# VectorE multiplies every second gathered key page itself, from page pair 5 on

## The chip, the cores and the metric

The kernel runs on 8 cores of one Trainium2 chip. All cores run the same program on their own slice: a block of 128 prompt tokens and one of the eight samples each. The metric is device time in microseconds (us) of the slowest core. Engine names are those of the profile: PE (TensorE, matrix products), DVE (VectorE), ACT (ScalarE), POOL (GpSimd), SP (the DMA queue that loads weights and stores results).

## What is computed

One inference step of a decoder layer that has two branches side by side: differential attention and a gated DeltaNet. For the part that is changed here only the decode attention of the sample matters. Each sample has 4096 past tokens in a paged cache of 32 pages; their keys are gathered through a page table, and the query is multiplied with every key:

```python
past_k = cache_k[l][page_table].reshape(n_dec, past_len, A_HEADS, A_HD)
s = jnp.einsum('nqhmd,nkhmd->nhmqk', q, k).astype(jnp.float32) * (A_DH ** -0.5)
p = jax.nn.softmax(jnp.where(mask, s, -jnp.inf), axis=-1)
```

With one query token per sample this is, for each key, an elementwise product with the query and sums over groups of 64. The prompt's DeltaNet branch needs, among other things, the inverse of 64 x 64 triangular systems, and the projections `h @ w_in` run on PE throughout.

## The kernel before

The order of the instructions of each engine is written out by hand; semaphores tie the engines together, and each engine works strictly in its own order, so an instruction that waits holds up all behind it.

**The pages.** Two pages make one gather: `GATHERS` = 16 gathers g = 0 to 15 (called page 0 to page 15 below), each a 128 x 1024 tile in one of the two slots of the ring `pages` (`PAGE_RING` = 2, slot g % 2). POOL issues the gathers (an indirect DMA, line 472), so that page g + 2 can only be fetched when page g has been used. POOL then multiplies a page with the query `qB`, which is spread over all partitions (line 493), into the buffer that `products(g)` names: `prod`, or for odd g below `PAIRED` = 9 the second buffer `t2s`. DVE sums each product over groups of 64 into `sc` (line 1052, `scores(g)`), and counts it in `page_red`. POOL counts its products in `page_mul`; DVE's reduce waits for that, and POOL's product waits for `page_red`, so that the buffer is free.

**What stands around it.** On POOL, `score(0)` to `score(3)` come first, then eight instructions that split weights, then `score(4)` to `score(15)` one after the other, then the first gather of the value cache. On DVE the reduces of pages 4 to 15 are placed inside the inversion: `invert(j)`, j = 0 to 30, is a chain of two dependent instructions per step (lines 1100 and 1101), and `SCORE_STEPS` = (10, 12, 14, 15, 17, 18, 20, 21, 23, 24, 26, 28) says before which step page 4, 5, ... 15 is reduced. Step 30 signals `x_inv`.

**Who waits for it.** SP sends the inverse to DRAM and reads it back in another layout (`xd_dram`, lines 402 to 405), and DVE transposes it (line 1134). On PE the value tiles 0 to 5 and a part of 6 need nothing of this; then PE waits for `qk_done`, which DVE gives after step 30 (line 1126, then line 1429's matmuls), does the rest of value tile 6 and three of eight parts of tile 7, and then needs the transposed inverse for the first `lift`.

The helper `link` lets DVE wait for its own preceding instruction.

Of the kernel before, what the change touches and what calls it, by code (L numbers as in the profile page):

```python
# [26 lines left out]
ALU = mybir.AluOpType  # L27
# [13 lines left out]
DH = 64  # L41
NPAGE = 32
TPR = 2
ROWS_PER_PAGE = P // TPR
GATHERS = NPAGE // TPR
PAGE_RING = 2
SCORED = 4
PAIRED = 9
# [43 lines left out]
def _program(nc, a, ctx):  # L92
    def sb(name, shape, dt=F32):
        return ctx.enter_context(nc.sbuf_tensor(name, shape, dt))
# [6 lines left out]
    s = Semaphores()  # L101
# [19 lines left out]
    def once(name):  # L121

        return next((s[group], names.index(name) + 1) for group, names in ONCE.items() if name in names)
# [22 lines left out]
    pages = sb("pages", [P, PAGE_RING, TPR * W])  # L146
    prod = sb("prod", [P, TPR * W])
# [10 lines left out]
    sc = sb("sc", [P, NPAGE + 1, 2 * AH])  # L158
    pr = sb("pr", [P, NPAGE + 1, 2 * AH])
    qB = sb("qB", [P, W])  # L160
# [24 lines left out]
    def const(name):  # L185
        at = sum(n for _, n in LAYOUT[:[name for name, _ in LAYOUT].index(name)])
        return cst[:, at:at + dict(LAYOUT)[name]]
# [29 lines left out]
    t2f = t2s[:].rearrange("p e n -> p (e n)")  # L217
# [74 lines left out]
    def each(ap, n):  # L292

        return ap.unsqueeze(1).to_broadcast([ap.shape[0], n, ap.shape[1]])
# [3 lines left out]

    def products(g):

        return t2f if g % 2 and g < PAIRED else prod[:]

    def PT_bank(h, g):

# [150 lines left out]
    def _(po):  # L455
        link = Link(po, s["p_"])
# [11 lines left out]
        def gather(name, g, freed, count):  # L468

            if count:  # L470
                po.wait_ge(s[freed], count)
            nc.gpsimd.indirect_dma_start(  # L472
                pages[:, g % PAGE_RING, :], None, a[name],
                bass.IndirectOffsetOnAxis(ap=ridx[:, g:g + 1], axis=0)).then_inc(s[f"page_in{g % PAGE_RING}"], 16)
# [8 lines left out]

        def score(g):

            po.wait_ge(s[f"page_in{g % PAGE_RING}"], 16 * (g // PAGE_RING + 1))
            if g >= 2:
                po.wait_ge(s["page_red"], g - 1 if g < PAIRED else g)
            else:
                po.wait_ge(*once("qB_ready"))  # L490
            if g == 1:
                po.wait_ge(*once("q2_done"))
            nc.gpsimd.tensor_tensor(products(g).rearrange("p (a n) -> p a n", a=TPR), pages[:, g % PAGE_RING, :].rearrange("p (a n) -> p a n", a=TPR),  # L493
                                    each(qB[:], TPR), ALU.mult).then_inc(s["page_mul"], 1)
            if g + PAGE_RING < GATHERS:
                gather("cache_k", g + PAGE_RING, "page_mul", g + 1)

        def mask(c):

# [14 lines left out]
        for g in range(SCORED):  # L514
            score(g)
        for k in range(KD):
            weights_lo(po, nc.gpsimd, AV, k)
        for g in range(SCORED, GATHERS):
            score(g)
        gather("cache_v", 0, "page_mul", GATHERS - PAGE_RING + 1)  # L520
        for k in range(KD):
            weights_lo(po, nc.gpsimd, AK, k)

# [7 lines left out]
        g = PAGE_RING  # L531
# [345 lines left out]
    def _(dve):  # L877
        link = Link(dve, s["v_"])
        V = nc.vector
# [168 lines left out]
        V.tensor_copy(egB, ps[:, 6, 96:100]).then_inc(s["egB_evac"], 1)  # L1048

        def scores(g):  # L1050
            dve.wait_ge(s["page_mul"], g + 1)
            V.tensor_reduce(sc[:, TPR * g:TPR * g + TPR, :].rearrange("p a e -> p (a e)"), products(g).rearrange("p (e d) -> p e d", d=DH),  # L1052
                            AX_X, ALU.add).then_inc(s["page_red"], 1)

        def key_norms(c):
# [22 lines left out]
        for c in range(NT):  # L1078
# [5 lines left out]
            if c == 4:  # L1084
                query_silu()
        conv(4)
        scores(0)

        def invert_start():
# [19 lines left out]
        for j in range(31):  # L1109
            if j == 1:  # L1110
                conv(5)
                scores(1)
            if j == 3:
                scores(2)
            if j == 4:
                conv(6)
                scores(3)
            if j == 9:
                conv(7)
            if j in SCORE_STEPS:  # L1120
                scores(SCORED + SCORE_STEPS.index(j))
            invert(j)
# [15 lines left out]
        for G in range(2):  # L1138
            e = slice(16 * G, 16 * G + 16)
# [218 lines left out]
    def _(pe):  # L1358
# [74 lines left out]
        def egB_read(_):  # L1433
            pe.wait_ge(s["egB_evac"], 1)
# [550 lines left out]
```

## Time and profile before

| | |
|---|---|
| median of 3 runs | 537.77 us (536.65 to 539.52) |
| the profiled execution | 537.37 us, its slowest core (5) spans 535.8 us |
| spans of the eight cores | 523.9 to 535.8 us |
| busy share of the span on core 5 | PE 83%, DVE 55%, POOL 41%, ACT 36% |
| mean granted TensorE clock on core 5 | 0.936 |

A busy share is an average over stages that have different limits. Which engine sets the pace of a stage is read from the chain of waits (followed back from the last instruction) and from the timeline of each engine in that stretch: in a timeline row the bracket at the end tells how long the engine was idle before the row, and what it had been waiting for. All rows below are of core 5. Between the end of the core's span and the profiled execution's own time lie 1.6 us.

### The profile page before, as it was taken

To read this page: it belongs to the slowest core of one execution; us is meant where nothing else is said; L and a number is where in the kernel's file an instruction comes from. 1 tells how busy PE (TensorE), PEld (TensorE's weight loads), DVE (VectorE), ACT (ScalarE), POOL (GpSimd) and SP (SyncE) were. 2 spreads that over 40 slices of the span, in tenths; PEclk is the share of its full clock that TensorE was granted. 3 is DMA by queue.
4 is the path that set the end of the run, shared out by engine and by line. 5 is a ranking of instruction groups with operands and counts; after the bars stand their busy time and mean duration, and the time that the engine had idled before them with its cause. 6 is when DMAs were issued, how large, how long until landed. Compare 5 with 4: busy or idle time off the path is not lost.

```text
span 535.8 us, 10068 instructions; the slowest of 8 cores (523.9 to 535.8 us)
## 1 busy us (share of the span) xinstructions
PE 447.2 (83%) x3643; PEld 317.4 (59%) x3643; DVE 292.9 (55%) x537; ACT 190.4 (36%) x375; POOL 217.5 (41%) x162
## 2 busy tenths in 40 slices
PE   0999899698999379942978999999685777998997
PEld 0777665577886247832657888886441354456454
DVE  2972577347877777655300786564182756776121
ACT  3930443464411424410374132114232445563010
POOL 0001001674752387874053224347393647565000
PEclk9999999998999879985987999999886979899999
DMA  7761016731141163433232303444518767735001
GB/s 178 238 196 59 23 33 188 213 124 17 17 122 40 46 150 119 119 118 118 42 74 78 106 1 119 139 138 143 135 61 174 206 189 232 265 106 198 35 2 41
DMA packets 32816, 61.62 MB, mean 115 GB/s; under 512 B 11640, under 2 KB 12032, under 8 KB 32384
## 3 DMA queue, kind: packets, MB, share of 16 engines
q1 hardware_dynamic: 28160, 44.20, 29.0%
q0 software_dynamic: 4608, 16.78, 10.0%
q8 instruction: 30, 0.49, 0.4%
q14 instruction: 18, 0.15, 0.1%
HBM read 58.31 MB, written 2.67 MB: 114 GB/s over the span
## 4 chain that ended last, share of the span: by engine, by line
PE 52%; DMA 13%; POOL 10%; DVE 10%; issue 8%; ACT 4%; SPq 2%; DVEq 0%; ACTq 0%; POOLq 0%
PE ps L1378 23%; DMA wraw<-in_w_chunks 7%; POOL prod L493 5%; PE ps L1371 4%; POOL wlo L349 4%; PE ps L1867 3%; PE ps L1846 3%; DVE sc L1052 3%; PE ps L1401 2%; PE ps L1529 2%; SPq L360 2%; DMA big<-in_xT 2%; DMA pages<-in_cache_v,ridx 2%; PE ps L1514 2%; PE ps L1672 1%
## 5 line engine op out<-in xcount | busy, mean ns | idle before, releaser
L349 POOL TENSOR_TENSOR wlo<-wraw,whi 128x512 fp32r<-128x512 f32 x72 | 99.3, 1407 | 78.7 <-ACT whi L585 78.6
L1378 PE MATMUL ps<-whi,xhi 128*128 128x512 f32 x176 | 81.3, 462 | 9.9 <-POOL wlo L349 9.9
L460 POOL TENSOR_TENSOR sm<-sm,half 128x8 f32<-128x8 f32 (+3 forms) x18 | 22.9, 1276 | 121.8 <-DVE sm L914 69.3
L1378 PE MATMUL ps<-wlo,xhi 128*128 128x512 f32 x176 | 71.5, 406 | 0.0
L1378 PE MATMUL ps<-whi,xlo 128*128 128x512 f32 x176 | 71.3, 405 | 0.0
L1378 PE MATMUL ps<-xhi,whi 128*128 128x512 f32 x128 | 54.2, 424 | 8.1 <-DVE wlo L349 8.1
L1371 PE MATMUL ps<-wraw,xcol 128*1 128x128 f32 x768 | 39.3, 282 | 25.8 <-DMA wraw<-in_w_chunks 24.9
L585 ACT ACTIVATE whi<-wraw 128x512 fp32r<-128x512 f32 x72 | 42.5, 626 | 46.0 <-PE ps L1371 45.8
L1378 PEld LDWEIGHTS ps<-whi,xhi 128*128 128x128 f32 x176 | 34.4, 195 | 31.0 <-issue 27.0
L1378 PE MATMUL ps<-xhi,wlo 128*128 128x512 f32 x128 | 51.4, 402 | 0.0
L1378 PE MATMUL ps<-xlo,whi 128*128 128x512 f32 x128 | 51.2, 400 | 0.0
L1371 PEld LDWEIGHTS ps<-wraw,xcol 128*1 128x1 f32 x768 | 11.1, 81 | 62.1 <-issue 60.8
L1378 PEld LDWEIGHTS ps<-wlo,xhi 128*128 128x128 f32 x176 | 34.5, 196 | 8.3
L1378 PEld LDWEIGHTS ps<-whi,xlo 128*128 128x128 f32 x176 | 34.8, 198 | 4.2 <-issue 0.2
L896 DVE SCALAR_TENSOR_TENSOR big<-vmem,cst,big 128x1024 f32<-128x1024 f32 x24 | 32.5, 1353 | 7.9 <-ACT utail L608 6.1
L1378 PEld LDWEIGHTS ps<-xhi,whi 128*128 128x128 f32 x128 | 25.0, 195 | 15.7 <-issue 11.3
L493 POOL TENSOR_TENSOR prod<-pages,qB 128x1024 f32<-128x1024 f32 x12 | 29.6, 2465 | 7.4 <-DVE sc L1052 7.2
L1165 DVE SCALAR_TENSOR_TENSOR t2s<-ps,egn,big 128x128 f32<-128x128 f32 x32 | 9.0, 344 | 39.2 <-PE ps L1642 39.2
L1378 PEld LDWEIGHTS ps<-xlo,whi 128*128 128x128 f32 x128 | 24.9, 194 | 5.7
L1378 PEld LDWEIGHTS ps<-xhi,wlo 128*128 128x128 f32 x128 | 25.0, 195 | 4.4
L472 POOL DMA_INDIRECT pages<-in_cache_v,ridx x16 | 15.7, 984 | 27.0 <-PE ps L1672 23.9
L1430 PE MATMUL ps<-cst,gb 128*128 128x128 f32 x72 | 10.6, 294 | 18.1 <-DVE sm L1129 17.7
(358 smaller groups left out, 814.8 us busy)
## 6 DMA issues: line engine op xcount, KB each, us to landing
wraw<-in_w_chunks SPq DMA_DIRECT2D x96, 256.0 KB, 4.0
big<-in_xT SPq DMA_DIRECT2D x8, 512.0 KB, 8.9
big<-in_w_out SPq DMA_DIRECT2D x2, 2048.0 KB, 9.9
big<-in_w_up_b SPq DMA_DIRECT2D x1, 2048.0 KB, 10.4
xmem<-in_w_up_a SPq DMA_DIRECT2D x1, 2048.0 KB, 10.9
ld_dram<-big SPq DMA_DIRECT2D x32, 16.0 KB, 1.5
kwork<-ld_dram SPq DMA_DIRECT2D x1, 512.0 KB, 4.1
xd_dram<-kwork SPq DMA_DIRECT2D x1, 512.0 KB, 3.1
```

The costliest lines, as they stand in the source:

```text
L349: ops.tensor_tensor(wlo[:, k, :], raw(n, k), whi[:, k, :].bitcast(F32), ALU.subtract).then_inc(s[lo_signal(n)[0]], 1)
L360: sp.dma_start(dst, src).then_inc(s[name], 16)
L460: return nc.gpsimd.tensor_tensor(dst, src, n, ALU.pow).then_inc(signalled(signal), 1)
L472: nc.gpsimd.indirect_dma_start(pages[:, g % PAGE_RING, :], None, a[name], bass.IndirectOffsetOnAxis(ap=ridx[:, g:g + 1], axis=0)).then_inc ...
L493: nc.gpsimd.tensor_tensor(products(g).rearrange("p (a n) -> p a n", a=TPR), pages[:, g % PAGE_RING, :].rearrange("p (a n) -> p a n", a=TPR ...
L585: nc.scalar.activation(whi[:, k, :], raw(n, k), ACT.Copy).then_inc(s["whi_ready"], 1)
L896: ins = V.scalar_tensor_tensor(yv, ub[:, f % 2, tap:tap + SEQ], convw[:, AH + f, tap:tap + 1], yv, ALU.mult, ALU.add)
L1052: V.tensor_reduce(sc[:, TPR * g:TPR * g + TPR, :].rearrange("p a e -> p (a e)"), products(g).rearrange("p (e d) -> p e d", d=DH), AX_X, AL ...
L1371: ins = T.matmul(ps[32 * g:32 * g + 1, 7, 0:HD], xcol[:, k:k + 1], raw(n, k)[:, g * HD:(g + 1) * HD], start=(k == 0), stop=(k == KD - 1), ...
L1378: ins = T.matmul(dst, left[u], right[v], start=first and i == 0, stop=last and i == 2, **more)
L1846: ins = T.matmul(bank((2, 0)[m] + i), src[:, k, :], w[:, k, i, :], start=(k == 0), stop=(k == AH - 1))
L1867: ins = T.matmul(bank(i), yT[:, k * P:(k + 1) * P], wout[:, k, i * W:(i + 1) * W], start=(k == 0), stop=(k == KD - 1))
```

## The change

From page 5 on, DVE multiplies the odd pages (5, 7, 9, 11, 13, 15) with the query itself, in place in the ring slot, and reduces the slot. POOL multiplies only the even pages. Gathers stay with POOL, in the old order; the slot of an odd page is free when DVE has reduced it, so that the gather of page g + 2 for odd g from 5 on waits for `page_red` in place of `page_mul`. The counts of `page_mul` are adapted, page 6 takes `t2s`, and the first value gather waits for the product of page 14.

```diff
     def products(g):
-        return t2f if g % 2 and g < PAIRED else prod[:]
+        return t2f if g % 2 and g < SCORED or g % 4 == 2 and SCORED < g < PAIRED else prod[:]
+
+    def by_dve(g):
+        return g % 2 == 1 and g > SCORED
...
         def score(g):
+            if by_dve(g):
+                if g + PAGE_RING < GATHERS:
+                    gather("cache_k", g + PAGE_RING, "page_red", g + 1)
+                return
             po.wait_ge(s[f"page_in{g % PAGE_RING}"], 16 * (g // PAGE_RING + 1))
             if g >= 2:
-                po.wait_ge(s["page_red"], g - 1 if g < PAIRED else g)
+                po.wait_ge(s["page_red"], g - 1)
...
             if g + PAGE_RING < GATHERS:
-                gather("cache_k", g + PAGE_RING, "page_mul", g + 1)
+                gather("cache_k", g + PAGE_RING, "page_mul", g + 1 if g < SCORED else (g + SCORED) // 2 + 1)
...
-        gather("cache_v", 0, "page_mul", GATHERS - PAGE_RING + 1)
+        gather("cache_v", 0, "page_mul", (GATHERS + SCORED) // 2)
...
         def scores(g):
-            dve.wait_ge(s["page_mul"], g + 1)
-            V.tensor_reduce(sc[:, TPR * g:TPR * g + TPR, :].rearrange("p a e -> p (a e)"), products(g).rearrange("p (e d) -> p e d", d=DH),
+            if by_dve(g):
+                page = pages[:, g % PAGE_RING, :]
+                dve.wait_ge(s[f"page_in{g % PAGE_RING}"], 16 * (g // PAGE_RING + 1))
+                link(V.tensor_tensor(page.rearrange("p (a n) -> p a n", a=TPR), page.rearrange("p (a n) -> p a n", a=TPR), each(qB[:], TPR), ALU.mult))
+            else:
+                page = products(g)
+                dve.wait_ge(s["page_mul"], g + 1 if g < SCORED else (g + SCORED) // 2 + 1)
+            V.tensor_reduce(sc[:, TPR * g:TPR * g + TPR, :].rearrange("p a e -> p (a e)"), page.rearrange("p (e d) -> p e d", d=DH),
                             AX_X, ALU.add).then_inc(s["page_red"], 1)
```

POOL, from the weight split to the product of page 6, before (`page_in0` and `page_in1` say that a page has landed in slot 0 or 1):

```order
L349 TENSOR_TENSOR wlo<-wraw,whi 128x512 [waits whi_ready] x8
L493 TENSOR_TENSOR prod<-pages,qB 128x1024 [waits page_in0,page_red]
L472 DMA pages<-in_cache_k,ridx 128x1024 [waits page_mul]
L493 TENSOR_TENSOR t2s<-pages,qB 128x1024 [waits page_in1,page_red]
L472 DMA pages<-in_cache_k,ridx 128x1024 [waits page_mul]
L493 TENSOR_TENSOR prod<-pages,qB 128x1024 [waits page_in0,page_red]
```

and the same place now:

```order
L353 TENSOR_TENSOR wlo<-wraw,whi 128x512 [waits whi_ready] x8
L501 TENSOR_TENSOR prod<-pages,qB 128x1024 [waits page_in0,page_red]
L476 DMA pages<-in_cache_k,ridx 128x1024 [waits page_mul]
L476 DMA pages<-in_cache_k,ridx 128x1024 [waits page_red]
L501 TENSOR_TENSOR t2s<-pages,qB 128x1024 [waits page_in0,page_red]
```

The product of page 5 is gone from POOL; the gather of page 7 (fourth row) now waits for DVE's reduce of page 5, and stands ahead of the product of page 6.

DVE, pages 5 and 6 with the inversion steps around them (j = 11 to 13), before:

```order
L1101 TENSOR_TENSOR kwork<-kwork,ps 128x20x12 [waits v_]
L1052 TENSOR_REDUCE sc<-t2s 128x16 [waits v_,page_mul]
L1100 TENSOR_TENSOR ps<-ps,kwork 128x247
L1101 TENSOR_TENSOR kwork<-kwork,ps 128x19x13 [waits v_]
L1100 TENSOR_TENSOR ps<-ps,kwork 128x252 [waits v_]
L1101 TENSOR_TENSOR kwork<-kwork,ps 128x18x14 [waits v_]
L1052 TENSOR_REDUCE sc<-prod 128x16 [waits v_,page_mul]
```

and now:

```order
L1115 TENSOR_TENSOR kwork<-kwork,ps 128x20x12 [waits v_]
L1062 TENSOR_TENSOR pages<-pages,qB 128x1024 [waits v_,page_in1]
L1066 TENSOR_REDUCE sc<-pages 128x16 [waits v_]
L1114 TENSOR_TENSOR ps<-ps,kwork 128x247
L1115 TENSOR_TENSOR kwork<-kwork,ps 128x19x13 [waits v_]
L1114 TENSOR_TENSOR ps<-ps,kwork 128x252 [waits v_]
L1115 TENSOR_TENSOR kwork<-kwork,ps 128x18x14 [waits v_]
L1066 TENSOR_REDUCE sc<-t2s 128x16 [waits v_,page_mul]
```

DVE has one more instruction, the product, ahead of the reduce of page 5, which waits for the page itself and no longer for POOL. The reduce of page 6 still waits for POOL's product.

## Rows read from the trace of the kernel before

**Rows 1.** The page, chain that ended last: share of the span by line.

```profile
PE ps L1378 23%; DMA wraw<-in_w_chunks 7%; POOL prod L493 5%; PE ps L1371 4%; POOL wlo L349 4%; PE ps L1867 3%; PE ps L1846 3%; DVE sc L1052 3%; PE ps L1401 2%; PE ps L1529 2%; SPq L360 2%; DMA big<-in_xT 2%; DMA pages<-in_cache_v,ridx 2%; PE ps L1514 2%; PE ps L1672 1%
```

**Rows 2.** Timeline of PE: start us, us, engine line op, [idle before <-releaser].

```profile
251.40 2.05 PE L1430 MATMUL ps<-cst,gb 128*128 128x128 f32 x8 [17.75 <-DVE sm L1129]
...
261.97 0.18 PE L1588 MATMUL ps<-kwork,big 32*32 32x32 f32 x1 [0.41 <-DVE pages L1134]
```

**Rows 3.** Chain that ended last, in order of time, 190 to 300 us: start, us, what.

```profile
250.28 3.12 DMA xd_dram<-kwork
...
255.19 5.30 DMA kwork<-xd_dram
...
260.58 1.26 DVE pages L1134
```

**Rows 4.** Timeline of POOL, pages 4 to 15: gathers (L472) and products (L493).

```profile
201.85 1.16 POOL L472 DMA_INDIRECT pages<-in_cache_k,ridx  x1 [0.77 <-POOL prod L493]
...
206.21 0.98 POOL L472 DMA_INDIRECT pages<-in_cache_k,ridx  x1 [0.77 <-POOL t2s L493]
207.21 2.40 POOL L493 TENSOR_TENSOR prod<-pages,qB 128x1024 f32<-128x1024 f32 x1
...
235.83 0.99 POOL L472 DMA_INDIRECT pages<-in_cache_k,ridx  x1 [1.19 <-issue]
...
244.78 2.34 POOL L493 TENSOR_TENSOR prod<-pages,qB 128x1024 f32<-128x1024 f32 x1 [1.47 <-DVE sc L1052]
247.27 0.98 POOL L472 DMA_INDIRECT pages<-in_cache_v,ridx  x1
```

**Rows 5.** Timeline of DVE, pages 4 to 15: reduces (L1052) and inversion steps (L1100, L1101).

```profile
203.47 1.22 DVE L1052 TENSOR_REDUCE sc<-prod 128x16 f32<-128x1024 f32 x1 [0.17 <-DVE kwork L1101]
204.61 0.40 DVE L1100 TENSOR_TENSOR ps<-ps,kwork 128x231 f32<-128x231 f32 x1
...
206.71 1.22 DVE L1052 TENSOR_REDUCE sc<-t2s 128x16 f32<-128x1024 f32 x1 [0.17 <-DVE kwork L1101]
...
211.14 0.42 DVE L1100 TENSOR_TENSOR ps<-ps,kwork 128x255 f32<-128x255 f32 x1
211.67 0.42 DVE L1101 TENSOR_TENSOR kwork<-kwork,ps 128x255 f32<-128x255 f32 x1
213.89 1.22 DVE L1052 TENSOR_REDUCE sc<-t2s 128x16 f32<-128x1024 f32 x1 [1.80 <-POOL t2s L493]
...
236.34 0.35 DVE L1101 TENSOR_TENSOR kwork<-kwork,ps 128x192 f32<-128x192 f32 x1
...
244.56 0.30 DVE L1100 TENSOR_TENSOR ps<-ps,kwork 128x135 f32<-128x135 f32 x1
...
245.75 0.27 DVE L1101 TENSOR_TENSOR kwork<-kwork,ps 128x112 f32<-128x112 f32 x1
247.23 1.22 DVE L1052 TENSOR_REDUCE sc<-prod 128x16 f32<-128x1024 f32 x1 [1.21 <-POOL prod L493]
```

**Rows 6.** The instructions of line 969: duration ns min/median/max, starts, form.

```profile
L969 DVE TENSOR_TENSOR vmem<-vmem x7: 1218/1223/1226, 16.3 to 36.3; 128x1024 f32<-128x1024 f32 x7
```

**Rows 7.** Timeline of POOL, a value gather that PE releases.

```profile
369.72 1.01 POOL L472 DMA_INDIRECT pages<-in_cache_v,ridx  x1 [0.78 <-PE ps L1672]
```

**Rows 8.** Line 472's gathers, issue to landing: ten of 200 to 246 us; all 32.

```profile
DMA to landing us min/median/max: 4.4/4.5/4.6
...
DMA to landing us min/median/max: 4.0/4.5/8.3
```

**Rows 9.** Timeline of ACT: its first instruction behind the wait for page 8's reduce.

```profile
229.96 0.28 ACT L740 ACTIVATE t2s<-ps 128x128 f32<-128x128 f32 x1 [3.15 <-PE ps L1401]
```

**Rows 10.** Timeline near 144 and 151 us: DVE and POOL at the same time.

```profile
143.87 2.38 POOL L493 TENSOR_TENSOR prod<-pages,qB 128x1024 f32<-128x1024 f32 x1
144.03 2.23 DVE L1066 TENSOR_TENSOR mk<-mk,rk 128x4 f32<-128x4 f32 x1
...
151.30 1.69 POOL L472 DMA_INDIRECT pages<-in_cache_k,ridx  x1 [0.79 <-POOL t2s L493]
```

## The prediction

> **What bounds the kernel now.** I read the chain that ended last first, then the timelines of the engines it passes through in the stretch that the diff touches. The chain gives POOL's page products 5% of the span and DVE's reduces 3% [rows 1]: the pages are on the path that sets the end, although neither engine is full over the whole run. PE's timeline says what this costs: it stands idle for 17.75 us until 251.40, waiting for a small DVE instruction right behind the last inversion step [rows 2]. From there everything hangs on the end of that loop: the inverse leaves for DRAM at 250.28, comes back by 260.5, is transposed on DVE at 260.58 [rows 3], and PE, which meanwhile does what is left of its value tiles, waits for that transpose for another 0.41 us at 261.97 [rows 2]. So both ways on from the loop start at its end, and a microsecond there is a microsecond of the kernel.
>
> Inside the loop the pace is POOL's. A gather starts 0.77 us after the product that frees its slot, takes 0.98, the next product follows at once and takes 2.40 [rows 4]: 4.17 us a page, 8.35 a pair. DVE waits for POOL ahead of its reduces, 1.80 us at page 7 and still 1.21 at page 15 [rows 5]. The reduce of page 5 ends at 206.71 + 1.22 = 207.93, that of page 15 at 247.23 + 1.22 = 248.45 [rows 5]: 40.52 us for five pairs.
>
> **The change part by part.** Removed: six products from POOL, some 2.4 us each. If nothing else happened, POOL would be far ahead of DVE. Added to DVE: six products of 128 x 1024 f32 with both inputs in SBUF. The same form on the same engine takes 1.22 us [rows 6]; I take 1.23, and 0.10 for the `link` between it and the reduce, the distance of the two linked instructions of an inversion step (0.42 us long, 0.53 apart [rows 5]).
>
> Moved: the release of the odd slots. The gather of page 7 now waits until DVE has reduced page 5. What is queued behind it on POOL is the product of page 6 and the gather of page 8; who waits for those is DVE's reduce of page 6, behind which stand the next inversion step and the product of page 7. That closes a ring through both engines, once per pair: POOL may not run ahead during DVE's odd page, and DVE has only two inversion steps to do while POOL gathers and multiplies. The two engines, which overlapped before, take turns. I price one turn from the end of an odd reduce to the end of the next odd reduce:
>
> - wait to start of the gather 0.77, the gather 0.98, hand-over 0.02, the product of the even page 2.40 [rows 4];
> - hand-over to DVE 0.1 (page 15's reduce starts at 247.23, its product ended at 244.78 + 2.34 = 247.12) [rows 4, 5], reduce of the even page 1.14 until the next instruction starts (204.61 - 203.47) [rows 5];
> - one inversion step with the 0.17 gap behind it: (211.67 - 211.14) + 0.42 + 0.17 = 1.12 [rows 5];
> - product of the odd page with its link 1.33, reduce 1.22 [rows 5, 6].
>
> Sum 9.08. It is longer than the 8.35 of before by 0.7. The two other inversion steps of the pair (at most 2 x 1.12) lie beside gather and product (4.17) and cost nothing. Pages 7, 9, 11 and 13 follow this form; the inversion step shrinks from 1.12 to 0.98 by page 12 (two instructions of 0.35, with 0.11 between them and 0.17 behind [rows 5]) and the product to 2.34 [rows 4], so I get 9.08, 9.08, 9.03 and 8.90. From page 13 to 15 there are two inversion steps between the reduces, (245.75 - 244.56) + 0.27 + 0.17 = 1.63 [rows 5], so 9.53. Five turns: 45.62.
>
> The head: page 4 is as before. Page 5 has landed long ago, so DVE begins its product where it began the reduce, at 206.71, and ends the reduce at 206.71 + 1.33 + 1.22 = 209.26, later by 1.33. In sum the reduce of page 15 ends at 209.26 + 45.62 = 254.88 instead of 248.45: **+6.4 us**. The three inversion steps behind it are unchanged. Added to the profiled execution's 537.37 this is 543.8; that execution lies 0.4 below the median of the runs shown, so against the median it is 537.77 + 6.4 = 544.2, which I give.
>
> What I cost at nothing. The landing: a gather needs 4.5 us from its issue (4.4 to 4.6 in this stretch [rows 8]); in a turn the odd page's gather starts 0.77 behind the reduce and the product of that page comes 0.98 + 0.02 + 2.40 + 0.1 + 1.14 + 1.12 = 5.76 later, so 1.25 us of cover. The moved first value gather: it stands behind the last even product, and nothing in the loop waits for it. ACT's squares in `t2s` need page 8 reduced; by my turns that is done one turn and a half into the loop, near 224, and ACT came to them at 229.96, held by PE [rows 9].
>
> The least certain term is the 0.77. No row of this loop shows a gather released by DVE. A gather released by PE waited 0.78 [rows 7], those released by POOL's own product 0.77, one 1.19 [rows 4]; where the wait had long been satisfied, the gather came 0.15 behind the product (247.27 against 247.12). I take 0.77, as the released ones are nearest. The ends: 0.15 takes 5 x 0.62 = 3.1 off, 541.1; 1.19 adds 5 x 0.42 = 2.1, 546.3.
>
> **The rivals.** *Blocking between the two engines.* A DVE operation on only 128 x 4 elements took 2.23 us beside a POOL product, and both ended together (144.03 + 2.23 and 143.87 + 2.38); a gather at 151.30 took 1.69 instead of 0.98 [rows 4, 10]. The 128 x 4 operation had two SBUF inputs, as the new DVE products have. For it: six such instructions in the busiest place of POOL. Against it: in a turn POOL's products never coincide with DVE's, as each waits for the other; only the gather of the next even page comes near, 0.6 us ahead of DVE's product (product end + 0.77 + 0.98 against 0.1 + 1.14 + 1.12). From a gather 0.6 later on, it decides; at worst a whole gather, 0.98, is added in five turns: +4.9, 549.1. The Trainium skill, page "SBUF — State Buffer", section "Who interferes with whom", has the rule: a VectorE instruction with two SBUF inputs and a GpSimd instruction that reads SBUF use one read interface, and whoever comes second fully blocks. The 2.23 us agree; here the waits keep the two apart.
>
> *Late landing.* If a gather takes over 5.76 us, DVE waits for its own page. The slowest of all 32 took 8.3 [rows 8]; at that, 2.54 a turn, five turns, 12.7: 556.9. Against it stands that the ten gathers of this stretch lie within 0.2 us.
>
> *Faster: POOL does not stop for DVE.* If the gathers of odd pages were let go before DVE has reduced the slot, DVE alone would set the pace: two steps 2.2, reduce 1.14, step 1.12, product 1.33, reduce 1.14, an estimate of 6.9 a pair from the rows above. Five pairs 34.5, with the head -4.7: 533.1. The point from which this decides is whether the gather goes ahead of the reduce. A release at the reduce, even with nothing else on POOL in the way, leaves 0.77 + 4.5 + 1.33 + 1.22 = 7.82 a pair, 39.1 in five, and with the head of 1.33 no gain at all (40.4 against 40.52). With two slots a gain needs the early release, and the order of POOL, with the wait for `page_red` ahead of the even product, speaks against it.
>
> *The delay does not reach the end.* Something later might have waited anyway, as a weight load that does not depend on the loop. Against it: the chain goes on through PE, POOL's splits and loads that a split releases, and I find no place of more than the 0.41 us of rows 2. About 538.
>
> **How the numbers follow.** About 0.5%, 2.7 us, is what a measurement of this kernel can tell from no change. Turn-taking as above 0.84; blocking 0.04; late landing 0.03; no delay at the end 0.05; faster 0.04. That gives slower 0.91, same 0.05, faster 0.04. The range takes the ends of the uncertain release, 541.1 and 546.3, and about 1 us for the spread of runs (before: 536.65 to 539.52): 540.5 to 547.5. It leaves out the rivals, 0.16.
>
> **What would show it.** Right: in the timeline the odd reduces come 9.0 us apart, each followed after 0.77 by a gather and then POOL's product; POOL idle 3 to 4 us a pair until a DVE reduce; DVE products of 1.2 us; the last odd reduce 6.4 later, counted from POOL's product of page 4; PE's idle time ahead of its first matmul of line 1430's kind 24 us instead of 17.75. Wrong: DVE products of over 1.5 us (blocking), DVE idle ahead of them until a page has landed (late landing), odd reduces less than 8 us apart (an early release), or 6 us more in the loop with no later end (absorbed).

## The result, and the profile after

The changed kernel takes 544.69 us (median of 20 runs, 540.74 to 550.39); the kernel before, run beside it, 536.65 us. The ratio is 1.0137, 95% interval 1.0106 to 1.0168: slower by 7.3 us, 5.7 to 9.0. The medians are over all runs, while the ratio compares only those in the faster of two states that executions of both kernels fall into. The profiled execution of after took 542.72 us; its slowest core is core 3, and all rows of after are of that core where nothing else is said. First the page: the span, busy time, and the chain that ended last by engine and by line.

```profile
span 541.0 us, 10062 instructions; the slowest of 8 cores (526.8 to 541.0 us)
...
PE 446.2 (82%) x3643; PEld 317.1 (59%) x3643; DVE 300.6 (56%) x543; ACT 190.5 (35%) x375; POOL 203.2 (38%) x156
...
PE 53%; DVE 16%; DMA 12%; issue 6%; POOL 6%; ACT 4%; SPq 2%; DVEq 0%; ACTq 0%; POOLq 0%
```

POOL went from 41% busy to 38%, DVE from 55% to 56%. No engine became full; the time was lost in waits. POOL's timeline shows them (start, us, engine, line, operation; the bracket is the idle time ahead, and what ended it):

```profile
200.49 1.17 POOL L476 DMA_INDIRECT pages<-in_cache_k,ridx  x1 [0.77 <-POOL prod L501]
208.68 0.94 POOL L476 DMA_INDIRECT pages<-in_cache_k,ridx  x1 [7.02 <-DVE sc L1066]
209.63 2.40 POOL L501 TENSOR_TENSOR t2s<-pages,qB 128x1024 f32<-128x1024 f32 x1
212.81 0.98 POOL L476 DMA_INDIRECT pages<-in_cache_k,ridx  x1 [0.77 <-POOL t2s L501]
217.71 0.94 POOL L476 DMA_INDIRECT pages<-in_cache_k,ridx  x1 [3.92 <-DVE sc L1066]
218.67 2.40 POOL L501 TENSOR_TENSOR prod<-pages,qB 128x1024 f32<-128x1024 f32 x1
```

In [rows 4] gather, product, gather, product followed each other with only the 0.77 between them. Now POOL stands idle for DVE ahead of each gather that an odd page's reduce releases, 7.02 us the first time and 3.4 to 3.9 from then on, and the product queued behind that gather stands with it. DVE's timeline in the same stretch, products (L1062) and reduces (L1066):

```profile
205.36 1.23 DVE L1062 TENSOR_TENSOR pages<-pages,qB 128x1024 f32<-128x1024 f32 x1 [0.17 <-DVE kwork L1115]
206.69 1.22 DVE L1066 TENSOR_REDUCE sc<-pages 128x16 f32<-128x1024 f32 x1
...
212.14 1.22 DVE L1066 TENSOR_REDUCE sc<-t2s 128x16 f32<-128x1024 f32 x1 [2.33 <-POOL t2s L501]
...
214.39 1.22 DVE L1062 TENSOR_TENSOR pages<-pages,qB 128x1024 f32<-128x1024 f32 x1 [0.17 <-DVE kwork L1115]
215.72 1.22 DVE L1066 TENSOR_REDUCE sc<-pages 128x16 f32<-128x1024 f32 x1
...
252.12 1.22 DVE L1066 TENSOR_REDUCE sc<-pages 128x16 f32<-128x1024 f32 x1
```

The same instant appears in both: the reduce of page 5 ends at 206.69 + 1.22 = 207.91, and the gather starts at 208.68, 0.77 later. The product of page 6 ends at 212.03, and DVE, idle for 2.33 us, starts its reduce at 212.14. Each engine waits for the other once a pair. The waits view of 195 to 256 us (engine, line, waited for: us in total, times, longest) sums both sides:

```profile
POOL pages L476 <- DVE sc L1066: 18.7, 4, 7.0
DVE sc L1066 <- POOL prod L501: 9.7, 4, 2.6
...
POOL pages L476 <- DMA pages<-in_cache_k,ridx: 3.4, 1, 3.4
```

The last of these three is booked under a landing, but the gather at 244.61 starts 0.77 behind the reduce that ends at 242.61 + 1.22. On PE the delay arrives whole, in the row that answers to the first of [rows 2]:

```profile
256.29 2.04 PE L1444 MATMUL ps<-cst,gb 128*128 128x128 f32 x8 [23.99 <-DVE sm L1143]
```

PE stands for 23.99 us instead of 17.75: 6.24 more. In the mean of the eight cores it is 24.00 instead of 17.78.

### The profile page after: what moved, and what is told of

It reads as the page before. It is cut to its first block, busy times and chain, and to the rows that moved or that the text cites. A ratio compares the mean times of both kernels' runs of the same rounds, so it can differ in the third digit from the quotient of the medians.

```text
span 541.0 us, 10062 instructions; the slowest of 8 cores (526.8 to 541.0 us)
## 1 busy us (share of the span) xinstructions
PE 446.2 (82%) x3643; PEld 317.1 (59%) x3643; DVE 300.6 (56%) x543; ACT 190.5 (35%) x375; POOL 203.2 (38%) x156
## 4 chain that ended last, share of the span: by engine, by line
PE 53%; DVE 16%; DMA 12%; issue 6%; POOL 6%; ACT 4%; SPq 2%; DVEq 0%; ACTq 0%; POOLq 0%
PE ps L1392 23%; DMA wraw<-in_w_chunks 8%; PE ps L1385 4%; DVE sc L1066 3%; PE ps L1881 3%; PE ps L1860 3%; POOL wlo L353 2%; DVE big L904 2%; POOL prod L501 2%; PE ps L1415 2%; PE ps L1686 2%; DMA big<-in_xT 2%; SPq L364 2%; PE ps L1543 2%; PE ps L1528 2%
## 5 line engine op out<-in xcount | busy, mean ns | idle before, releaser
L593 ACT ACTIVATE whi<-wraw 128x512 fp32r<-128x512 f32 x72 | 42.7, 625 | 49.5 <-PE ps L1385 49.3
L1392 PEld LDWEIGHTS ps<-whi,xhi 128*128 128x128 f32 x176 | 34.5, 196 | 29.0 <-issue 24.8
L1392 PEld LDWEIGHTS ps<-wlo,xhi 128*128 128x128 f32 x176 | 34.5, 196 | 8.2
L476 POOL DMA_INDIRECT pages<-in_cache_k,ridx x16 | 16.9, 1054 | 33.9 <-DVE sc L1066 18.7
```

What stands on the lines that cost most here:

```text
L476: nc.gpsimd.indirect_dma_start(pages[:, g % PAGE_RING, :], None, a[name], bass.IndirectOffsetOnAxis(ap=ridx[:, g:g + 1], axis=0)).then_inc ...
L593: nc.scalar.activation(whi[:, k, :], raw(n, k), ACT.Copy).then_inc(s["whi_ready"], 1)
L1392: ins = T.matmul(dst, left[u], right[v], start=first and i == 0, stop=last and i == 2, **more)
```

## The experiments

One measure serves all of them: **the loop**, from the start of POOL's product of page 4 to the end of DVE's reduce of page 15, read from the two timelines. It repeats within 0.1 us over the eight cores: 50.75 to 50.84 before, 56.98 to 57.02 after. That is +6.2 us. "Kernel" is the ratio of times with its interval, always to runs of the kernel before in the same comparison. Lines of after that an edit removes carry "-".

| | loop, us | kernel |
|---|---|---|
| before | 50.8 | 1 |
| the change | 57.0 | 1.0137 [1.0106, 1.0168] |
| wait alone | 58.5 | 1.0185 [1.0124, 1.0247] |
| change without DVE's product | 49.2 to 51.5 | 1.0075 [1.0038, 1.0112] |
| slot released at the product | 50.7 to 51.2, one core 52.7 | 1.0043 [0.9999, 1.0086] |
| even page first | 56.3 to 59.1 | 1.0126 [1.0039, 1.0212] |
| third slot | 48.4 to 50.2, two cores 53.5 | 1.0072 [1.0029, 1.0114] |
| four slots, DVE six pages | 49.0 to 49.4 | 1.0045 [1.0006, 1.0083] |
| four slots, DVE two pages | 42.5 | 0.9904 [0.9860, 0.9949] |
| four slots, POOL all pages | 43.4 to 43.6 | 0.9882 [0.9809, 0.9954] |

**The wait alone.** The kernel before, where only the gathers of odd pages from 7 on wait for the reduce; POOL still multiplies every page.

```diff
-                gather("cache_k", g + PAGE_RING, "page_mul", g + 1)
+                gather("cache_k", g + PAGE_RING, "page_red" if g % 2 and g > SCORED else "page_mul", g + 1)
```

> The kernel before, with one edit: the gathers of pages 7, 9, 11, 13 and 15 wait for DVE's reduce of the page in their slot, as in the change, but POOL still multiplies every page. So the wait without the extra work on DVE. Theory (turn-taking: the odd slot is released by DVE's reduce, and POOL stands still until then): a pair is wait 0.77, gather 0.98, product 2.40, wait 0.77, gather 0.98, product 2.40, hand-over 0.1, reduce 1.22, with 0.04 between, 9.66; five pairs 48.2 instead of 40.5, so the reduce of page 15 ends 58.5 us after the start of page 4's product instead of 50.8, and the kernel is slower by 7.7 (1.014 of before). Rival (the six products of 1.33 us on DVE are what costs): no change. Rival (blocking between the engines' SBUF reads): no change, since no product moved.

The loop took 58.47 to 58.54. POOL's timeline on core 1 shows the wait, 2.10 us where [rows 4] have 0.77:

```profile
217.06 0.98 POOL L472 DMA_INDIRECT pages<-in_cache_k,ridx  x1 [2.10 <-DVE sc L1052]
218.06 2.41 POOL L493 TENSOR_TENSOR prod<-pages,qB 128x1024 f32<-128x1024 f32 x1
```

The wait by itself costs 7.7 us of loop, more than the whole change: the slowdown needs no added product. (The kernel's ratio stands for 9.9 us, 6.6 to 13.2.) The change as a whole costs 1.5 less than its wait: five turns take 48.2 here and 45.4 in the change, and DVE's first product ahead of them takes 1.33 back.

**The change without DVE's product.** One line is taken out, so that the scores of the odd pages lack the query; waits and gathers are those of the change.

```diff
-                link(V.tensor_tensor(page.rearrange("p (a n) -> p a n", a=TPR), page.rearrange("p (a n) -> p a n", a=TPR), each(qB[:], TPR), ALU.mult))
```

> The changed kernel with DVE's products left out: odd pages from 5 on are reduced as gathered, without the query (so the scores of those pages are not the reference's). The waits and all else are those of the change. Turn-taking: a turn loses the 1.33 of the product and its link, 9.08 to 7.75; page 5's reduce ends as before (10.24 after page 4's product), five turns 39.0, the last reduce 49.2 after page 4's product, 1.6 less than before, 0.997. If the product lay beside POOL's work and only the wait counted, the loop would stay near 57.

On cores 1 and 5 the loop took 49.2 to 49.3 us, as expected: 57.0 less six products of 1.33 is 49.0. The other six came to 49.6 to 51.5, and core 7, the one with 51.5, shows why (POOL's timeline; line 1065 is the reduce there):

```profile
227.21 0.98 POOL L476 DMA_INDIRECT pages<-in_cache_k,ridx  x1 [0.77 <-POOL prod L501]
230.74 0.94 POOL L476 DMA_INDIRECT pages<-in_cache_k,ridx  x1 [2.55 <-DVE sc L1065]
233.15 2.34 POOL L501 TENSOR_TENSOR prod<-pages,qB 128x1024 f32<-128x1024 f32 x1 [1.47 <-DMA pages<-in_cache_k,ridx]
```

The turn had become so short that a page can land after it is wanted: the gather of page 12 starts at 227.21, and its product waits until 233.15, 5.9 us later, where the undisturbed turn of core 1 leaves 4.5. The kernel, expected 0.3% faster, was 0.75% slower, some 4 us. The loop does not show where these went, as it is no longer than before on seven of the eight cores.

**The slot released at the product.** DVE writes its product to free columns of `vmem`, and the gather waits for that product and no longer for the reduce.

```diff
-                    gather("cache_k", g + PAGE_RING, "page_red", g + 1)
+                    gather("cache_k", g + PAGE_RING, "odd_mul", (g - SCORED + 1) // 2)
...
-                link(V.tensor_tensor(page.rearrange("p (a n) -> p a n", a=TPR), page.rearrange("p (a n) -> p a n", a=TPR), each(qB[:], TPR), ALU.mult))
+                done = vmem[:, 3 * SEQ:4 * SEQ]
+                V.tensor_tensor(done.rearrange("p (a n) -> p a n", a=TPR), page.rearrange("p (a n) -> p a n", a=TPR), each(qB[:], TPR), ALU.mult).then_inc(s["odd_mul"], 1)
+                dve.wait_ge(s["odd_mul"], (g - SCORED + 1) // 2)
+                page = done
```

> The changed kernel with DVE's product written to free columns of the value buffer instead of in place, and the odd slot released by the product and no longer by the reduce behind it. Turn-taking: from product to product a turn is 0.77 + 0.98 + 0.02 + 2.40 + 0.1 + 1.14 + 1.12 + 1.23 = 7.76 instead of 9.08, the reduce of the odd page and its link falling beside POOL's gather and product; the last reduce ends 50.6 after page 4's product, as before (50.8): the kernel within 0.3% of before. Rival (work on DVE): the product is still there, loop near 57, 1.012.

The loop came back to 50.7 to 51.2 us on seven cores, what it was before, with all six products on DVE. DVE's product of page 7 on core 5:

```profile
213.55 1.23 DVE L1063 TENSOR_TENSOR vmem<-pages,qB 128x1024 f32<-128x1024 f32 x1 [0.17 <-DVE kwork L1118]
...
221.26 1.23 DVE L1063 TENSOR_TENSOR vmem<-pages,qB 128x1024 f32<-128x1024 f32 x1 [0.17 <-DVE kwork L1118]
```

and POOL's gather that it releases, 0.77 after its end:

```profile
215.55 0.94 POOL L476 DMA_INDIRECT pages<-in_cache_k,ridx  x1 [2.60 <-DVE vmem L1063]
```

Taking the reduce out of the ring, 1.22 and its link five times over, takes some 6 us off the loop: the ring through both engines is what set the pace. It is not a gain over the kernel before, though. A turn takes 7.71 (221.26 - 213.55), five take 39.1 instead of the 40.5 of before, and the 1.33 of DVE's first product fills the difference. On core 1, the one with 52.7, the products of pages 8 and 10 also wait 0.65 and 1.41 for their own page to land.

**The even page first.** POOL multiplies the even page before it waits for DVE, with two slots as in the change.

```diff
-            if by_dve(g):
-                if g + PAGE_RING < GATHERS:
-                    gather("cache_k", g + PAGE_RING, "page_red", g + 1)
-                return
...
+            if g > SCORED and g - 1 + PAGE_RING < GATHERS:
+                gather("cache_k", g - 1 + PAGE_RING, "page_red", g)
...
-        for g in range(SCORED, GATHERS):
+        for g in range(SCORED, GATHERS, 2):
```

> The changed kernel with POOL's order altered: the product of the next even page stands ahead of the gather that waits for DVE's reduce; two slots as before. Turn-taking, with the odd slot's own round as the floor (wait 0.77, landing 4.1 to 4.5, product 1.33, reduce 1.22, gap 0.17): 7.6 to 8.1 a pair, the last reduce 50 to 52.5 us after page 4's product, the kernel within 0.4% of before. Rival (work on DVE): as the change, 57 us, 1.012. Rival (blocking): POOL's product of page 8 may now meet DVE's product of page 7; over 53 us and DVE products of more than 2 us.

Expected 50 to 52.5, measured 56.3 to 59.1. POOL's timeline on core 7:

```profile
209.65 0.98 POOL L476 DMA_INDIRECT pages<-in_cache_k,ridx  x1
210.90 0.94 POOL L476 DMA_INDIRECT pages<-in_cache_k,ridx  x1 [0.27 <-issue]
216.25 2.40 POOL L497 TENSOR_TENSOR prod<-pages,qB 128x1024 f32<-128x1024 f32 x1 [4.41 <-DMA pages<-in_cache_k,ridx]
...
226.85 2.37 POOL L497 TENSOR_TENSOR prod<-pages,qB 128x1024 f32<-128x1024 f32 x1 [5.87 <-DMA pages<-in_cache_k,ridx]
```

and DVE's, in the same stretch:

```profile
214.29 1.22 DVE L1060 TENSOR_TENSOR pages<-pages,qB 128x1024 f32<-128x1024 f32 x1 [1.57 <-DMA pages<-in_cache_k,ridx]
```

The two gathers of a pair now leave together, and both engines then stand until the pages have landed (4.1 to 6.6 us from issue on this core, against 4.0 to 4.4 in the change). The even page is sent second and comes last: on this core its product starts 5.1 to 6.8 us after its gather did, DVE's product of the odd page 4.2 to 4.6 after its own, and the next two gathers stand behind the even product. With two slots and a release at the reduce, this order on POOL only exchanges one wait for another. The engines also met once: on four cores DVE's product of page 5 took 3.2 to 3.4 us, on the other four POOL's of page 6 took 2.8 to 3.3. This does not set the loop, which took 56.5 to 59.1 on the first four and 56.3 to 58.2 on the others.

**A third slot.** Pages 7, 11 and 15 go to free columns of `vmem`, so that an odd gather need not wait for the odd page just before it.

```diff
+    third = vmem[:, 3 * SEQ:4 * SEQ]
...
-                if g + PAGE_RING < GATHERS:
-                    gather("cache_k", g + PAGE_RING, "page_red", g + 1)
+                if g == SCORED + 1:
+                    gather("cache_k", g + PAGE_RING, "cy_done", 8)
+                elif g + PAGE_RING < GATHERS:
+                    gather("cache_k", g + PAGE_RING, "page_red", g - 1)
...
-                page = pages[:, g % PAGE_RING, :]
+                page = slot(g)
```

> The changed kernel with a third page slot: pages 7, 11 and 15 land in 1024 columns of the value tiles' buffer that are free during the loop, so that no odd gather waits for the reduce of the page just before it in its slot. The work of both engines is that of the change. Turn-taking: DVE sets the pace, 6.9 a pair, or the landing of the even pages does (0.77 + 4.3 + 2.4 = 7.5); the last reduce ends 46 to 48 us after the start of page 4's product, and the kernel takes 0.991 to 0.995 of before. Rival (work on DVE): the loop stays near 57, 1.012 of before. Rival (blocking): now the products of both engines are free to meet; if each of the six meets one, up to 2.4 us each, the loop comes to 55 or more.

On six cores the loop was shorter than before, 48.4 to 50.2. On cores 0 and 7 it was 53.5, and there DVE's products are long. POOL's timeline on core 0:

```profile
216.70 2.39 POOL L518 TENSOR_TENSOR prod<-pages,qB 128x1024 f32<-128x1024 f32 x1 [1.73 <-DVE sc L1083]
...
224.96 2.39 POOL L518 TENSOR_TENSOR prod<-pages,qB 128x1024 f32<-128x1024 f32 x1 [1.76 <-DVE sc L1083]
```

and DVE's:

```profile
217.59 2.58 DVE L1079 TENSOR_TENSOR vmem<-vmem,qB 128x1024 f32<-128x1024 f32 x1 [0.17 <-DVE kwork L1132]
...
225.85 2.59 DVE L1079 TENSOR_TENSOR pages<-pages,qB 128x1024 f32<-128x1024 f32 x1 [0.17 <-DVE kwork L1132]
```

DVE's product starts 0.89 into POOL's and ends 1.08 after it (217.59 + 2.58 against 216.70 + 2.39): it did nearly all of its 1.22 us once POOL was done. That is the blocking rival of the prediction, seen where the engines no longer take turns; on these two cores it came back in five of the six products. On the other six DVE's products took 1.23; where the engines met there, DVE was first and POOL paid (a product of up to 3.24, gathers of 1.80 to 1.85). The kernel, expected at 0.991 to 0.995 of before, took 1.0072.

**Four slots, DVE six pages.** The ring, `prod` and free columns of `vmem` as four slots, every product in place, each gather three pages ahead.

```diff
+    BY_DVE = (5, 7, 9, 11, 13, 15)
+    slots = [pages[:, 0, :], pages[:, 1, :], prod[:], vmem[:, 3 * SEQ:4 * SEQ]]
...
+            if g > SCORED and g + 3 < GATHERS:
+                gather("cache_k", g + 3, "page_red", g)
```

> Page 4 on: four slots (the ring, the product buffer, and the free columns of the value buffer), every product in place, odd pages on DVE and even ones on POOL; a gather waits only for the reduce of the page three before the one gathered last. Nothing of the release is left. Turn-taking: DVE alone sets the pace, 6.9 a pair at first and 6.6 later, the last reduce 45.5 to 46.5 us after page 4's product, 0.990 to 0.992 of before. Rival (work on DVE): 57, 1.012. Rival (blocking): DVE products of up to 1.2 + 2.4 us where POOL multiplies at the same time, loop of 48 to 55 us, around before's time.

POOL's timeline on core 2:

```profile
206.96 2.41 POOL L515 TENSOR_TENSOR prod<-prod,qB 128x1024 f32<-128x1024 f32 x1
```

and DVE's:

```profile
207.25 3.22 DVE L1082 TENSOR_TENSOR pages<-pages,qB 128x1024 f32<-128x1024 f32 x1 [0.17 <-DVE kwork L1134]
```

The product of page 5 is blocked on every core (3.22 us, 2.0 too long), that of page 13 takes 2.37 to 2.7; the rest take 1.23. Together these 3.2 us or more are about the distance from the 45.5 to 46.5 expected to the 49.0 to 49.4 measured.

**Four slots, POOL all pages.** The same with an empty `BY_DVE`:

```diff
-    BY_DVE = (5, 7, 9, 11, 13, 15)
+    BY_DVE = ()
```

> The four-slot kernel with every product on POOL, as in the kernel before; only the slots and the release differ from before. Turn-taking theory: what paced the kernel before was the 0.77 that POOL stood between its product and the gather released by it, and with the release long past this falls to 0.15, so a page costs POOL 0.15 + 0.98 + 0.02 + 2.40 = 3.55 instead of 4.17, and the last four pages have no gather behind them; with a slow start for the new slot (gathers of pages 7 and 8 behind page 5) the last reduce ends 41 to 43 us after page 4's product starts, against 50.8 before, and the kernel takes 0.982 to 0.988 of before if the later stages stay. Rival (the loop is paced by DVE or by landing, and slots do nothing for POOL): 50.8, 1.00.

This is faster than both kernels, 0.9882 [0.9809, 0.9954], with no product on DVE. POOL's timeline on core 1:

```profile
212.36 0.98 POOL L493 DMA_INDIRECT prod<-in_cache_k,ridx  x1 [0.16 <-issue]
213.35 2.41 POOL L515 TENSOR_TENSOR pages<-pages,qB 128x1024 f32<-128x1024 f32 x1
215.93 0.98 POOL L493 DMA_INDIRECT vmem<-in_cache_k,ridx  x1 [0.16 <-issue]
```

A gather whose slot has long been free starts 0.16 behind the product, not 0.77. A page costs 3.57 (215.93 - 212.36) instead of 4.17, and the loop is 7.3 us shorter than before, 43.5 where 41 to 43 was expected.

**Four slots, DVE two pages.** `BY_DVE = (7, 11)`.

> As the four-slot kernel with all products on POOL, but pages 7 and 11 are multiplied by DVE in place. POOL is relieved of two products of 2.4, DVE gets two of 1.33. Without blocking DVE and POOL end nearly together, the last reduce 40 to 42 us after page 4's product. With blocking as in the four-slot kernel with six DVE products (3.22 and 2.4 us where POOL multiplied at the same time), one or two of the two DVE products wait up to 2.4: 42 to 45. Kernel 0.982 to 0.99 of before.

The loop is 42.5 on all cores, with DVE products of 1.23. POOL paid where the two met: its product of page 8 took 2.8 beside DVE's of page 7, and one gather 1.9. The loop is 1.0 us shorter than with POOL alone, yet the kernel is not: 0.9904 against 0.9882, intervals that overlap.

**What the loop does not explain.** In several kernels the time does not follow the loop. With four slots and six pages the loop is 1.8 us shorter than before, the kernel 2.4 us longer (0.0045 x 535); with a third slot and without DVE's product it is likewise. One place where time can go is a stretch behind the first `lift`. The windows view (stretch, its length, PE busy, granted clock, DMA share, GB/s) shows it on the cores of after; a granted clock of 1.00 is 2.4 GHz:

```profile
core 0: us, PE busy (x), PEclk, DMA share, GB/s
285.00:290.00 5.00, 5.00 (x45) 0.50 0.78 193
290.00:295.00 5.00, 5.00 (x37) 0.50 0.01 1
295.00:300.00 5.00, 4.95 (x67) 0.88 0.17 52
300.00:305.00 5.00, 3.62 (x27) 1.00 0.23 49
...
core 5: us, PE busy (x), PEclk, DMA share, GB/s
285.00:290.00 5.00, 5.00 (x48) 0.50 0.53 167
290.00:295.00 5.00, 5.00 (x33) 0.50 0.01 3
295.00:300.00 5.00, 5.00 (x45) 0.50 0.22 52
300.00:305.00 5.00, 3.58 (x28) 0.50 0.34 55
305.00:310.00 5.00, 5.00 (x27) 0.78 0.68 263
```

On every core the clock falls to its lower level, 1.2 GHz, after pauses of PE behind the first lift (on these two PE was busy for 3.9 and 4.0 us of 275 to 280, and for 2.4 and 2.9 of 280 to 285). On some, core 5 here, it stays there some 10 us longer, with PE as busy. Over the 40 us behind the lift the granted clock is then 0.70 instead of 0.83 to 0.87 (one core of the wait alone has 0.79). The stage from the first lift to the scan (from PE's line 1602 to its line 1731 in after) took 122.8 us in the mean before, with none of eight cores at 0.70; 124.4 after, with three; 126.9 with DVE on two pages, with four (the expectation below counts five); 123.2 with four slots and POOL alone, with none. Four of the kernels were run a second time, to see whether this belongs to the kernel or to chance:

> The same kernel as e5_four_slots_pool, for a second look at one row: the granted clock in the 40 us behind the first lift, core by core. In the first look it was 0.83 on all eight cores, and the stage from the first lift to the scan took 121.3 to 126.1 us. Theory 1 (how many cores keep the lower clock for longer belongs to the kernel): again at most one core at about 0.70. Theory 2 (chance of the execution): any count, as likely four as none. The loop: reduce of page 15 ends 43.4 to 43.6 us after the product of page 4 starts, by both.

> The same kernel as e6_four_slots_two, for a second look. In the first, five of eight cores showed 0.70 in the 40 us behind the first lift, the stage took 126.1 to 130.1 us on these, and the kernel did not gain what its loop (42.5 us) had gained on the one before. Theory 1 (belongs to the kernel): again four or more cores at about 0.70. Theory 2 (chance): any count.

> The same kernel as e4_four_slots, for a second look. In the first, four of eight cores showed 0.70 behind the first lift. Theory 1: again three or more. Theory 2: any count. The loop: 49.0 to 49.4 us, with a DVE product of about 3.2 us, by both.

> The changed kernel itself, for a second look. In the first, three of eight cores showed 0.70 behind the first lift, where the kernel before had none. Theory 1: two to four cores at 0.70, and the stage from the first lift to the scan 1 to 2 us longer in the mean than 122.8. Theory 2: any count. The loop: reduce of page 15 ends 57.0 us after the product of page 4 starts, by both.

| cores at 0.70 (mean length of the stage, us) | first run | second run |
|---|---|---|
| four slots, POOL all | 0 (123.2) | 1 (123.9) |
| four slots, DVE two | 4 (126.9) | 6 (124.9) |
| four slots, DVE six | 4 (126.0) | 5 (126.4) |
| the change | 3 (124.4) | 3 (123.7) |

The loops came back (43.5, 42.5, 49.0 and 57.0), and the counts lie close together, which speaks for the kernel and against chance; two executions of each do not settle it. Of the kernels profiled once, before and the wait alone have none such core, the change without DVE's product and the slot released at the product one each, the third slot three and the even page first four. So where only POOL multiplies there was never more than one, and where both engines multiply there were three to six, but for the one of the slot released at the product. Which pause of PE decides it was not found.

Nor is it shown that this is where the kernels lose their time. The mean stage of one kernel differs by up to 2.0 us between two executions, and in both of the change the slowest core, 3, is not among those at 0.70.

## Why the prediction was right, and where it was not

**The pace.** Taking turns was the forecast, 9.08, 9.08, 9.03, 8.90, 9.53. The odd reduces of after start at 206.69, 215.72, 224.75, 233.76, 242.61 and 252.12, distances of 9.03, 9.03, 9.01, 8.85 and 9.51: 45.43 instead of 45.62. Of the 0.05 a turn by which most terms were too large, 0.04 is the released gather, 0.94 where [rows 4] had 0.98.

**The least certain term.** The release by DVE took 0.77, the value taken, and not one of its ends. The 0.16 of the four-slot kernel shows where the lower end holds: when the release is long past.

**The head.** 1.33 forecast; the reduce of page 5 ends 10.24 us after the product of page 4 starts before, and 11.57 after. Exact. In sum the loop grew by 6.2, forecast 6.4.

**From the loop to the end.** "A microsecond there is a microsecond of the kernel" held for PE's wait (6.2 in the mean) and nearly for the lift. The transpose of the inverse comes 6.8 us later counted from the product of page 4 (61.5 to 68.3, means over the cores), 0.6 of it a longer way through DRAM, but PE's first lift only 6.0 later (64.4 to 70.4). Before, PE came to the lift 0.1 to 3.1 us after the transpose had ended, depending on the core, and that slack took up a part; the prediction had looked at core 5 alone, which has 0.1. The stage behind the lift is 1.6 longer than before in the first profiled run of the change and 0.9 in the second. That makes 6.0 + 1.6 and 6.1 + 0.9, 7.0 to 7.6, inside the measured 5.7 to 9.0. The forecast had no term for that stage, and whether the stage is longer beyond chance is open.

That the 544.2 forecast lies within 0.5 of the 544.69 measured is in part luck: it was counted from 537.77, the median of three runs, where twenty gave 536.65. The change itself was forecast at 6.4 and measured at 7.3.

**What was costed at nothing.** Gathers landed 4.0 to 4.4 us after issue, DVE's product came 5.71 after the gather of its page started (208.68 to 214.39): the landing stayed hidden. The waits view names PE, not DVE, ahead of ACT's squares.

**The rivals.** Blocking did not happen in the change: on all eight cores DVE's products take 1.22 to 1.23, POOL's from page 6 on at most 2.42 and its gathers from page 7 on at most 0.99. The reason given, that the waits keep the two apart, is confirmed by the runs where they do not: 2.58 with a third slot, 3.22 with four. The rule cited from the Trainium skill, page "SBUF — State Buffer", section "Who interferes with whom", agrees with these rows; on the third slot's core 0 DVE came second, and its product ended 1.08 after POOL's. Late landing did not happen either, and neither did absorption beyond the 0.2 us between loop and lift (6.2 and 6.0).

**The step that was wrong** is in the rival "Faster", where nothing of the forecast rested on it. If the odd gathers were let go before DVE has reduced the slot, DVE alone was to set the pace, 6.9 a pair and 34.5 for five. The kernel with the slot released at the product lets them go before the reduce, and its turn is still 7.71, 39.1 for five: POOL stands 2.60 a pair for DVE's product, and the gather, the even product and its reduce follow behind that release as before. The ring became shorter but stayed closed. The 6.9 appear only with more slots, with the third slot between the first three odd products of core 1 (205.72, 212.60 and 219.50).

The other figure of that rival, 7.82 a pair for a release at the reduce "with nothing else on POOL in the way", is a floor that no run tests. In the kernel with the even page first, which has that release, the odd products start 9.10 and 10.20 apart (214.29, 223.39, 233.59), since the even page's landing and product are in the way, and DVE waits 1.57 to 2.49 for its page.

## What to carry to other kernels

Moving work from a busy engine to an idle one changes who releases the buffers, and with two slots a release that comes from the end of the other engine's work makes the two take turns: add up the ring, wait by wait, before counting the work saved. If that ring is the limit, more slots are worth more than another division of the work, as the four-slot kernel shows, which gained 1.2% with every product where it was. Where two engines then run freely, look for operations on both that read two SBUF inputs at the same instant, since a collision in a periodic loop can come back every period, as it did on two cores of the third slot. And check the kernel beside the loop: three of the kernels here (third slot, without DVE's product, four slots and six pages) have a shorter loop than before on most cores, and are slower.

## What the runs showed of the hardware that was not expected

- A gather on POOL starts 0.77 or 0.78 us after a release, whether POOL, PE or DVE gives it, and 0.16 after the product ahead of it when the release is long past: 0.6 us a page hangs on having the slot free early. One gather in each loop of before and of the change started 1.19 behind its product; why was not found.
- The collision of two products costs whoever comes second. In the kernel with the even page first, DVE's product began at 206.02, 0.14 ahead of POOL's, and took its 1.23; POOL's, at 206.16, took 3.34 instead of 2.40 on that core 7. Gathers are held up too: in the kernel with four slots and six pages one that started at 229.98, beside DVE's product of 229.83, took 1.90 instead of 0.98.
- How long the clock stays at 1.2 GHz behind the first lift differs between cores of one execution by some 10 us with the same program, and how many cores it stays low on came out alike in two executions of each of four kernels. On the change's cores at 0.70 the stage from the first lift to the scan is 3 us longer in the mean (126.4 against 123.2), half of what the loop lost; as the slowest core is not one of them, it is not shown that the kernel lost time by it.
